# A hybrid layer stack with routed experts: a convolution's filters get two accumulator banks and both directions per step

## The chip, the core and the metric

The kernel runs on one core of one Trainium2 chip. A core has a matrix engine (TensorE), three engines for elementwise work (VectorE, ScalarE, GpSimd, the last called POOL in the profile), a queue engine that issues transfers (SyncE, SP) and 16 transfer (DMA) engines between main memory and the on-chip buffer. Products go into eight accumulator banks of 128 x 512 float32. The metric is device time in microseconds (us) for one launch; shorter is better.

## The reference, cut to what matters

The reference runs three layers on 256 tokens of width 1024. The first has a three-part mixer; the second has latent attention; the third mixes with a long convolution. After each mixer stands a layer of routed experts: each token goes to 2 experts, 32 experts of inner width 512 in the first layer, 16 of width 256 in the second and third. The long convolution's filters depend on no token, only on weights:

```
hdn = jnp.sin(f3.astype(f32) * (hdn @ w3.astype(f32) + b3.astype(f32)))
h = (hdn @ w4.astype(f32)).reshape(L, HYENA_ORDER, 2, D_MODEL)
...
h = h * decay[:, None, None, :]
return h / (jnp.sum(jnp.abs(h), axis=0, keepdims=True) + EPS)
...
k2 = jnp.concatenate([h_fwd, jnp.zeros((1, D), jnp.float32), h_bwd[:0:-1]], axis=0)
k_f = jnp.fft.rfft(k2, axis=0)
```

For each of 2 orders and 1024 channels there is a forward and a backward filter of 256 taps, each divided by the sum of its absolute values. Their joint spectrum (real part, imaginary part and one Nyquist row) is what the third layer uses.

## The kernel before

One program holds all layers; each engine has its own instruction list (`sync_program`, `tensor_program`, `vector_program`, `scalar_program`, `pool_program`), and engines wait for each other on counting semaphores. `t.wait_ge(*at(...))` is such a wait on a named event, `done(...)` raises one. An engine works its list in order.

**Experts.** `experts(layer, behind)` goes through the experts in pairs, 16 pairs in layer "one" and 8 in each of the others. A pair's products on TensorE are, in this order: gate, up (both line 749), the row transposes for the next pair (`turn_rows`), in even pairs the slot products of later pairs, the transposes of the gated activations ("act"), and the two halves of the down product (line 785). Rows of tokens are gathered by POOL with an indirect transfer. VectorE scales the down product into one of three row buffers, `y_rows[pr % 3]`, and POOL scatters that buffer to main memory, where the rows are added up at the end of the layer. VectorE therefore waits for the scatter of three pairs before.

**Weights.** SyncE loads weights into five slots of 2 MB in turn, and each load waits until TensorE has spent the slot's last occupant. In layer "one" a pair needs six slots (gate, up and down, for each of two experts), in the others three.

**Banks.** `take` hands out banks 0 to 6 in turn, and `hold(7, ...)` names bank 7. Either one waits until the bank's last tile has been read (`drained`).

**Filters.** They are worked out during the experts of layer "one". `filters()` is a generator on each of TensorE, VectorE, ScalarE and POOL, and the pair loop calls it five times a pair on each engine (`step()`): on TensorE twice after the up product, once after the row transposes and slot products, once after the act transposes and once after the down product. Six steps are empty, three make the hidden layers. Then come four quarters of 256 channels, two orders each, eight steps for a turn (q, o). All of a turn's products use bank 7, one after another:

1. taps of the forward side (`"taps"`): hidden layer times last weights; VectorE multiplies by the decay into `hf`, ScalarE takes the absolute value into `ab`;
2. sums of the forward side: ones times `ab`; VectorE adds a small constant, takes the reciprocal and scales `hf`;
3. and 4. the same for the backward side, `hb`; afterwards VectorE makes the sum `ab` and the difference `hf` of both sides, with the event `both_sides`;
5. an empty step;
6. real part: Fourier matrix times `ab`; 7. imaginary part, times `hf`; 8. the Nyquist row. VectorE copies each out, and POOL writes it to main memory.

So 6 + 3 + 8 x 8 = 73 of the 80 steps of the layer hold filter steps.

Of the kernel before, what the change touches and what calls it, by code (L numbers as in the profile page):

```python
# [14 lines left out]
P = 128  # L15
# [99 lines left out]
class Board:  # L115
# [19 lines left out]
    def done(self, name, *events):  # L135
        return self.raised(name, 1, events)
# [30 lines left out]
def build(nc, a, out, marks):  # L167
    ctx = ExitStack()
    with ctx:
# [126 lines left out]
        hidden, turns, f_small = spare_cut(0, TOKENS), spare_cut(256, TOKENS), spare_cut(512, 208)  # L296
        hf, hb, ab = spare_cut(720, TT, QW), spare_cut(1232, TT, QW), spare_cut(1744, TT, QW)
        norm_r, f_imag, f_nyquist = spare_cut(2256, QW), spare_cut(2512, TT, QW), spare_cut(3024, QW)[0:1, :]
        f_real = filter_out[:, 0:2 * QW].rearrange("p (i c) -> p i c", i=TT)
# [61 lines left out]
        def expert_views(layer):  # L361
            n_grp, per, ff = EXPERTS[layer][0:3]
            n_exp, n_ft = n_grp * per, ff // P
            m = {"n_exp": n_exp, "n_ft": n_ft, "ff": ff, "pairs": n_exp // 2}
            m["logits"] = cut(440, TT, n_grp + n_exp)
            m["chosen"], m["place"], m["beyond"] = cut(520, TT, n_exp), cut(600, TT, n_exp), cut(680, TT, n_exp)
            m["table"] = cut(760, TT, n_exp, 3)
            m["comb"] = m["table"][:, :, :, 2]
            m["slot_w"] = cut(960, 16)
            m["hot"] = [cut(1000 + 512 * j, TT, 4, PLACES) for j in range(2)]  # L370
            m["rows"] = [cut(2024 + D * j, D) for j in range(2)]
            m["picked"] = [cut(4072 + D * j, KD, P) for j in range(2)]
            m["scatter"] = cut(6120, TT, P)
            m["gated"] = [cut(6376 + 512 * j, ff) for j in range(2)]
            m["act_cols"] = [cut(7400 + 512 * j, n_ft, P) for j in range(2)]
            m["y_rows"] = [cut(8424 + D * j, D) for j in range(3)]
            m["y_in"] = [cut(2024, 2, D), h_rows[:, :, :]]
            return m
# [171 lines left out]
        def tensor_program(e):  # L550
            t = Queue(e, board)
            holder, turn = [None] * 8, [0]

# [7 lines left out]
            def take(*tile):  # L561
                turn[0] += 1
                return hold((turn[0] - 1) % 7, *tile)

# [82 lines left out]
            def filters():  # L647
# [13 lines left out]
                for q in range(4):  # L661
                    for o in range(2):
                        half = halves64[o]
                        for side in range(2):
                            c0 = side * D + q * QW
                            b = hold(7, "taps", q, o, side)
                            for i in range(TT):
                                made = products(b[:, i * QW:(i + 1) * QW], [(hidden[half, i * P:(i + 1) * P], last_w[half, c0:c0 + QW])])
                            made.then_inc(*done(T, ("filled", "taps", q, o, side)))
                            yield  # L670
                            b = hold(7, "sums", q, o, side)
                            t.wait_ge(*at("absolute", q, o, side))
                            products(b[:, 0:QW], [(ones[:, :], ab[:, i, :]) for i in range(TT)]
                                     ).then_inc(*done(T, ("filled", "sums", q, o, side)))
                            yield
                        yield
                        t.wait_ge(*at("both_sides", q, o))
                        b = hold(7, "real", q, o)
                        for ft in range(TT):
                            made = products(b[:, ft * QW:(ft + 1) * QW],  # L680
                                            [(f_ahead[:, i, ft * P:(ft + 1) * P], ab[:, i, :]) for i in range(TT)])
                        made.then_inc(*done(T, ("filled", "real", q, o)))
                        yield
                        b = hold(7, "imag", q, o)
                        for ft in range(TT):
                            made = products(b[:, ft * QW:(ft + 1) * QW],
                                            [(f_ahead[:, i, TOKENS + ft * P:TOKENS + (ft + 1) * P], hf[:, i, :]) for i in range(TT)])
                        made.then_inc(*done(T, ("filled", "imag", q, o)))
                        yield
                        b = hold(7, "nyquist", q, o)  # L690
                        products(b[0:1, 0:QW], [(f_ahead[:, i, TOKENS:TOKENS + 1], ab[:, i, :]) for i in range(TT)]
                                 ).then_inc(*done(T, ("filled", "nyquist", q, o)))
                        yield

            def experts(layer, behind):
# [29 lines left out]
                def put_back(pr):  # L725
                    t.wait_ge(*at("drained", "scatter", layer))
                    for i in range(TT):
                        for half in range(2):
                            hs = slice(half * BANK, (half + 1) * BANK)
                            b = take("back", layer, half, i)  # L730
                            t.wait_ge(*at("drained", "down", layer, pr, half))
                            products(b[:, :], [(scatter[:, i, :], m["y_rows"][pr % 3][:, hs])]
                                     ).then_inc(*done(T, ("filled", "back", layer, half, i)))
# [301 lines left out]
            normed_cols(1, h_rows, router("one"))  # L1035
            t.wait_ge(*at("places"))
            experts("one", filters())
            rest("one")

# [107 lines left out]
        def vector_program(e):  # L1147
# [96 lines left out]
            def filters():  # L1244
# [17 lines left out]
                for q in range(4):  # L1262
                    v.wait_ge(*at("quarter", q))
                    decay, skip = decays[q % 2], skips[q % 2]
                    for o in range(2):
                        for side, dst in ((0, hf), (1, hb)):
                            v.wait_ge(*at("filled", "taps", q, o, side))
                            tt(dst, bank_of["taps", q, o, side][:, :].rearrange("p (i c) -> p i c", i=TT), decay, ALU.mult
                               ).then_inc(*done(V, ("drained", "taps", q, o, side)))
                            yield  # L1270
                            v.wait_ge(*at("filled", "sums", q, o, side))
# [5 lines left out]
                            tt(dst, dst, norm_r.unsqueeze(1).to_broadcast([P, TT, QW]), ALU.mult).then_inc(*done(V))  # L1277
                            yield
                        own()
# [4 lines left out]
                        tt(hf, hf, hb, ALU.subtract).then_inc(*done(V, ("both_sides", q, o)))  # L1284
                        yield
                        v.wait_ge(*at("filled", "real", q, o))
                        if (q, o) != (0, 0):
                            v.wait_ge(*at("kept", "real", *((0, q) if o else (1, q - 1))))
                        copy(f_real, bank_of["real", q, o][:, :].rearrange("p (i c) -> p i c", i=TT)).then_inc(*done(V, ("drained", "real", q, o)))
                        yield  # L1290
                        v.wait_ge(*at("filled", "imag", q, o))
# [12 lines left out]
            def experts(layer, behind):  # L1304
# [126 lines left out]
                for pr in range(pairs):  # L1431
# [23 lines left out]
                    v.wait_ge(*at("slot_w", layer, pr // 2))  # L1455
                    if pr >= 3:
                        v.wait_ge(*at("scattered", layer, pr - 3))
                    for half in range(2):
                        hs = slice(half * BANK, (half + 1) * BANK)
                        v.wait_ge(*at("filled", "down", layer, pr, half))  # L1460
                        stt(m["y_rows"][pr % 3][:, hs], bank_of["down", layer, pr, half][:, :], m["slot_w"][:, pr:pr + 1],
                            gates_row[:, 1, hs], ALU.mult, ALU.mult).then_inc(*done(V, ("drained", "down", layer, pr, half)))
# [457 lines left out]
        def scalar_program(e):  # L1920
# [58 lines left out]
            def filters():  # L1979
# [6 lines left out]
                for q in range(4):  # L1986
                    for o in range(2):
                        for side, dst in ((0, hf), (1, hb)):
                            s.wait_ge(*at("drained", "taps", q, o, side))
                            act(ab, dst, ACT.Abs).then_inc(*done(A, ("absolute", q, o, side)))  # L1990
                            yield
                            yield
                        for _ in range(4):
                            yield
# [279 lines left out]
        def pool_program(e):  # L2274
# [35 lines left out]
            def experts(layer, behind):  # L2310
# [11 lines left out]
                def scatter(pr):  # L2322
                    for half in range(2):
                        g.wait_ge(*at("drained", "down", layer, pr, half))
                    nc.gpsimd.indirect_dma_start(
                        y_kept[layer], bass.IndirectOffsetOnAxis(scatter_ids[:, pr:pr + 1], 0), m["y_rows"][pr % 3], None,
                        bounds_check=2 * TOKENS - 1, oob_is_err=False).then_inc(*landed(f"scattered{pr % 3}", ("scattered", layer, pr)))

# [13 lines left out]
                for _ in behind:  # L2342
                    pass
                for pr in range(max(0, pairs - 4), pairs - 1):
                    g.wait_ge(*at("scattered", layer, pr))
# [5 lines left out]
            def filters():  # L2351
# [20 lines left out]
                for q in range(4):  # L2372
                    for o in range(2):
                        for _ in range(8):
                            yield
# [172 lines left out]
```

## Time and profile before

| | us |
|---|---|
| median of 3 runs | 1671.48 |
| lowest and highest of these | 1669.35, 1679.6 |
| the profiled execution, its time | 1680.98 |
| the profiled execution, its span | 1679.2 |
| TensorE matmul busy in it | 1380.3 (82%) |

The span reaches from the first instruction to the last. The rows further below are of the profiled execution, and their times count from its start. The layer-one experts run from about 405 to 960 us. Matmul rows of float32 come in passes, so that one product of the program is two matmuls in a row's count.

### The profile page before, as it was taken

What the parts mean: (1) busy time and instruction counts of PE and PEld (TensorE: products, weight loads), DVE (VectorE), ACT (ScalarE), POOL (GpSimd) and SP (SyncE); (2) the same over time, 40 slices, a digit from 0 to 9 for tenths busy, and PEclk for the clock granted to TensorE, in tenths of its full rate; (3) what the DMA queues carried; (4) which work ended last, traced back from release to release, by engine and by line L of the source; (5) the groups of instructions that cost most, each with busy time, mean ns of one, the idle gap of its engine ahead of it and who ended that gap; (6) DMA issues with size and microseconds to landing.
All of it is one profiled execution on the core that took longest, in us unless ns stands there. A gap on an engine that the chain in (4) does not pass through costs nothing.

```text
span 1679.2 us, 14920 instructions
## 1 busy us (share of the span) xinstructions
PE 1380.3 (82%) x6050; PEld 682.1 (41%) x6050; DVE 548.4 (33%) x1225; ACT 274.8 (16%) x581; POOL 169.2 (10%) x218
## 2 busy tenths in 40 slices
PE   2899789986889989889889577887776998886776
PEld 0444335744324334333343133343222885553222
DVE  0213443523134332333322225323213335523212
ACT  2200542102011010100110133211111111111110
POOL 2000100000201101010011003101010002201100
PEclk9899897775989999999989888987999899987998
DMA  9944793642999999899999927954999511744996
GB/s 297 351 153 163 269 368 109 208 193 98 335 419 391 383 391 394 354 419 411 409 370 377 397 84 297 361 194 142 369 371 380 184 54 35 234 170 165 370 370 217
DMA packets 150651, 472.53 MB, mean 281 GB/s; under 512 B 13163, under 2 KB 79086, under 8 KB 131656
## 3 DMA queue, kind: packets, MB, share of 16 engines
q1 hardware_dynamic: 133784, 429.22, 67.1%
q0 software_dynamic: 15584, 38.76, 7.0%
q10 hardware_dynamic: 1200, 3.43, 0.5%
q8 instruction: 52, 0.85, 0.2%
q14 instruction: 31, 0.25, 0.0%
HBM read 467.70 MB, written 29.96 MB: 296 GB/s over the span
## 4 chain that ended last, share of the span: by engine, by line
PE 64%; DMA 14%; DVE 11%; SPq 5%; ACT 3%; issue 2%; DVEq 0%; POOL 0%; ACTq 0%
PE bank L567 27%; PE bank L749 16%; PE bank L785 8%; DMA weights<-in_w 6%; SPq L164 5%; DMA weights<-in_moe_w_up 5%; PE bank L572 4%; PE bank L901 4%; PE bank L641 3%; DMA weights<-in_w_mod 2%; PE bank L910 2%; DVE x L1417 1%; DVE spare L1275 1%; DVE small L1166 1%; DVE work L1156 1%
## 5 line engine op out<-in xcount | busy, mean ns | idle before, releaser
L749 PE MATMUL bank<-weights,work 128*64 128x512 f32 x1536 | 385.1, 631 | 55.8 <-DMA weights<-in_moe_w_up 39.1
L749 PEld LDWEIGHTS bank<-weights,work 128*64 128x64 f32 x1536 | 120.4, 145 | 307.7 <-issue 229.6
L785 PE MATMUL bank<-weights,work 128*64 128x512 f32 x768 | 179.3, 617 | 23.8 <-ACT work L2024 17.2
L572 PE MATMUL bank<-ident,work 128*128 128x128 f32 x582 | 98.0, 309 | 55.2 <-DVE work L1156 22.5
L567 PE MATMUL bank<-work 64*128 64x128 f32 (+9 forms) x808 | 117.9, 322 | 10.9 <-DVE work L1699 3.4
L572 PEld LDWEIGHTS bank<-ident,work 128*128 128x128 f32 x582 | 75.6, 175 | 101.9 <-issue 34.1
L785 PEld LDWEIGHTS bank<-weights,work 128*64 128x64 f32 x768 | 59.2, 142 | 126.0 <-issue 126.0
L567 PEld LDWEIGHTS bank<-work 128*64 128x64 f32 (+2 forms) x808 | 73.2, 185 | 56.5 <-issue 29.0
L1160 DVE SCALAR_TENSOR_TENSOR work<-bank,work,gates_row 128x512 f32<-128x512 f32 x64 | 48.0, 751 | 139.8 <-PE bank L785 139.8
L2013 ACT ACTIVATE work<-bank 128x512 f32<-128x512 f32 (+1 forms) x32 | 15.7, 491 | 446.3 <-PE bank L749 446.3
L1438 DVE TENSOR_TENSOR work<-bank,work 128x512 f32<-128x512 f32 x16 | 11.1, 692 | 232.7 <-PE bank L749 232.7
L567 PE MATMUL bank<-h_cols,weights 128*128 128x256 f32 x384 | 84.7, 384 | 1.3 <-DVE h_cols L1157 1.3
L567 PEld LDWEIGHTS bank<-h_cols,weights 128*128 128x128 f32 x384 | 74.0, 193 | 12.0 <-issue 1.7
L567 PE MATMUL bank<-weights,h_cols 128*128 128x512 f32 (+1 forms) x160 | 70.5, 602 | 2.5 <-DVE spare L1746 1.3
L567 PE MATMUL bank<-weights,work 128*128 128x512 f32 (+1 forms) x152 | 67.6, 594 | 4.2 <-DVE work L1777 3.7
L901 PE MATMUL bank<-weights,h_cols 128*128 128x512 f32 x160 | 70.4, 595 | 0.0
L1939 ACT ACTIVATE work<-bank,affine 128x128 f32<-128x128 f32 (+1 forms) x132 | 50.2, 459 | 120.3 <-PE bank L572 120.3
L641 PE MATMUL bank<-weights,c_rep 128*32 128x512 f32 x512 | 65.6, 633 | 0.0
L1441 DVE TENSOR_TENSOR work<-bank,work 128x256 f32<-128x256 f32 x16 | 6.8, 425 | 169.3 <-ACT work L2013 169.3
L567 PE MATMUL bank<-spare,work 128*128 128x256 f32 (+1 forms) x160 | 44.6, 423 | 18.7 <-DVE spare L1284 15.2
L1157 DVE TENSOR_SCALAR work<-bank,affine 128x128 f32<-128x128 f32 (+1 forms) x132 | 45.4, 405 | 21.1 <-PE bank L572 21.1
L572 PE MATMUL bank<-ident,h_rows 128*128 128x128 f32 x100 | 24.1, 419 | 34.4 <-ACT h_rows L1959 33.1
(296 smaller groups left out, 1337.0 us busy)
## 6 DMA issues: line engine op xcount, KB each, us to landing
weights<-in_w SPq DMA_DIRECT2D x96, 2048.0 KB, 14.1
weights<-in_ada_w SPq DMA_DIRECT2D x24, 2048.0 KB, 8.1
weights<-in_moe_w_gate SPq DMA_DIRECT2D x32, 1024.0 KB, 13.0
weights<-in_moe_w_up SPq DMA_DIRECT2D x32, 1024.0 KB, 14.2
weights<-in_moe_w_down SPq DMA_DIRECT2D x32, 1024.0 KB, 11.1
weights<-in_w_mod SPq DMA_DIRECT2D x12, 2048.0 KB, 11.1
weights<-in_hy_w_in SPq DMA_DIRECT2D x6, 2048.0 KB, 20.6
weights<-in_w_in SPq DMA_DIRECT2D x5, 2048.0 KB, 22.1
```

The costliest lines, as they stand in the source:

```text
L164: return self.engine.dma_start(out, in_)
L567: made = nc.tensor.matmul(out_ap, l, r, start=start and n == 0, stop=stop and n == len(pairs) - 1, skip_group_check=loose)
L572: return nc.tensor.transpose(out_ap, in_ap, ident[0:in_ap.shape[0], 0:in_ap.shape[0]])
L641: made = nc.tensor.matmul(banks[7][32 * j:32 * j + 32, :], rep[:, k0 + k, :], ws[:, k, j * BANK:(j + 1) * BANK], start=k0 + k == 0, stop=k ...
L749: made = nc.tensor.matmul(b[halves64[c], 0:width], cols[c][:, k, :], ws[:, k, :], start=k == 0, stop=k == KD - 1, skip_group_check=True)
L785: made = nc.tensor.matmul(b[halves64[c], :], m["act_cols"][j][:, ft, halves64[c]], wd[c][:, ft, hs], start=ft == 0, stop=ft == n_ft - 1, s ...
L901: made = nc.tensor.matmul(b[:, :], h_cols[:, k, i * P:(i + 1) * P], ws[:, k, :], start=k == 0, stop=k == KD - 1)
L910: made = nc.tensor.matmul(b[:, 0:hi - lo], ctx_cols[:, k, i * P:(i + 1) * P], ws[:, k, lo - c0:hi - c0], start=k == 0, stop=k == KD - 1)
L1156: return nc.vector.tensor_scalar(out_ap, p, s1, None, op0)
L1157: return nc.vector.tensor_scalar(out_ap, p, s1, s2, op0, op1)
L1160: return nc.vector.scalar_tensor_tensor(out=out_ap, in0=p, scalar=s, in1=q, op0=op0, op1=op1)
L1939: made = act(dst[:, k0 + k, :], bv[:, k, :], ACT.Identity, scale=affine[:, n, 1, k0 + k:k0 + k + 1], bias=affine[:, n, 0, k0 + k:k0 + k + 1])
```

## The change

- Filters use two banks: side 0 of taps and sums, real and Nyquist in bank 6, side 1 and imag in bank 7. While the experts of layer "one" run, `take` hands out six banks in place of seven.
- A turn has five steps in place of eight: taps of both sides; sums of both sides; an empty step; real and imag; Nyquist. With the 6 + 3 steps ahead, 49 of the layer's 80 steps hold filter steps. VectorE, ScalarE and POOL follow the same count.
- The absolute values of the backward side go into a buffer of their own, `ab_back`. It takes the place of the third row buffer: `y_rows` has two buffers in all three layers, and VectorE waits for the scatter of two pairs before.

Buffers and banks:

```
+        ab_back = cut(10472, TT, QW)
...
-            m["y_rows"] = [cut(8424 + D * j, D) for j in range(3)]
+            m["y_rows"] = [cut(8424 + D * j, D) for j in range(2)]
...
             def take(*tile):
                 turn[0] += 1
-                return hold((turn[0] - 1) % 7, *tile)
+                return hold((turn[0] - 1) % shared[0], *tile)
```

TensorE, one turn of the filters:

```
                         for side in range(2):
                             c0 = side * D + q * QW
-                            b = hold(7, "taps", q, o, side)
+                            b = hold(6 + side, "taps", q, o, side)
                             for i in range(TT):
                                 made = products(b[:, i * QW:(i + 1) * QW], [(hidden[half, i * P:(i + 1) * P], last_w[half, c0:c0 + QW])])
                             made.then_inc(*done(T, ("filled", "taps", q, o, side)))
-                            yield
-                            b = hold(7, "sums", q, o, side)
+                        yield
+                        for side, taps in ((0, ab), (1, ab_back)):
+                            b = hold(6 + side, "sums", q, o, side)
                             t.wait_ge(*at("absolute", q, o, side))
-                            products(b[:, 0:QW], [(ones[:, :], ab[:, i, :]) for i in range(TT)]
+                            products(b[:, 0:QW], [(ones[:, :], taps[:, i, :]) for i in range(TT)]
                                      ).then_inc(*done(T, ("filled", "sums", q, o, side)))
-                            yield
+                        yield
                         yield
                         t.wait_ge(*at("both_sides", q, o))
-                        b = hold(7, "real", q, o)
...
+                        for bank, kind, taps, at_ in ((6, "real", ab, 0), (7, "imag", hf, TOKENS)):
+                            b = hold(bank, kind, q, o)
+                            for ft in range(TT):
+                                made = products(b[:, ft * QW:(ft + 1) * QW],
+                                                [(f_ahead[:, i, at_ + ft * P:at_ + (ft + 1) * P], taps[:, i, :]) for i in range(TT)])
+                            made.then_inc(*done(T, ("filled", kind, q, o)))
                         yield
...
-                        b = hold(7, "nyquist", q, o)
+                        b = hold(6, "nyquist", q, o)
...
+            shared[0] = 6
             experts("one", filters())
+            shared[0] = 7
```

VectorE, one turn of the filters:

```
-                            yield
+                        yield
+                        for side, dst in ((0, hf), (1, hb)):
+                            own()
                             v.wait_ge(*at("filled", "sums", q, o, side))
...
                             tt(dst, dst, norm_r.unsqueeze(1).to_broadcast([P, TT, QW]), ALU.mult).then_inc(*done(V))
-                            yield
...
                         tt(hf, hf, hb, ALU.subtract).then_inc(*done(V, ("both_sides", q, o)))
                         yield
+                        yield
                         v.wait_ge(*at("filled", "real", q, o))
...
-                        yield
                         v.wait_ge(*at("filled", "imag", q, o))
```

VectorE, the experts:

```
-                    if pr >= 3:
-                        v.wait_ge(*at("scattered", layer, pr - 3))
+                    if pr >= 2:
+                        v.wait_ge(*at("scattered", layer, pr - 2))
```

ScalarE, one turn:

```
-                        for side, dst in ((0, hf), (1, hb)):
+                        for side, dst, taps in ((0, hf, ab), (1, hb, ab_back)):
                             s.wait_ge(*at("drained", "taps", q, o, side))
-                            act(ab, dst, ACT.Abs).then_inc(*done(A, ("absolute", q, o, side)))
-                            yield
-                            yield
-                        for _ in range(4):
+                            act(taps, dst, ACT.Abs).then_inc(*done(A, ("absolute", q, o, side)))
+                        for _ in range(5):
                             yield
```

POOL, one turn:

```
-                        for _ in range(8):
+                        for _ in range(5):
                             yield
```

## Rows read from the trace of the kernel before

**Rows 1.** The page, the span in 40 slices: transfer engines, tenths busy.

```profile
DMA  9944793642999999899999927954999511744996
```

**Rows 2.** Stretches (us): time; busy per engine (instructions); PEclk granted clock, DMA share, GB/s.

```profile
471.86:509.83 37.97, 33.22 (x140) 13.23 (x141) 12.85 (x26) 4.26 (x9) 3.04 (x3) 0.86 1.01 422
...
746.17:777.41 31.24, 28.43 (x140) 11.57 (x141) 10.14 (x20) 3.85 (x8) 2.81 (x4) 1.00 1.01 418
...
912.73:946.32 33.59, 23.10 (x102) 7.94 (x103) 2.19 (x3) 2.48 (x4) 2.38 (x4) 0.95 1.02 422
sum 474.46, PE 420.37 PEld 178.31 DVE 144.47 ACT 47.20 POOL 47.26; mean PE 30.03 PEld 12.74 DVE 10.32 ACT 3.37 POOL 3.38
```

**Rows 3.** The transfer view of the stretch 471.86 to 946.32 us.

```profile
DMA packets 28678, 186.57 MB, mean 393 GB/s; under 512 B 4958, under 2 KB 4962, under 8 KB 21216
```

**Rows 4.** TensorE's groups, 471.86 to 946.32: busy, mean ns | idle before.

```profile
L749 PE MATMUL bank<-weights,work 128*64 128x512 f32 x896 | 208.7, 603 | 10.9 <-DMA weights<-in_w 10.9
...
L567 PE MATMUL bank<-spare,work 128*128 128x256 f32 x128 | 36.4, 434 | 16.8 <-DVE spare L1284 15.2 <-DVE filter_out L1289 1.6
...
L567 PE MATMUL bank<-spare,ones 128*128 128x256 f32 x64 | 21.6, 469 | 13.4 <-ACT spare L1990 13.4
L567 PE MATMUL bank<-work,spare 64*128 64x256 f32 x64 | 18.5, 410 | 1.6 <-DVE spare L1156 1.0 <-DVE spare L1301 0.5
L567 PE MATMUL bank<-spare,work 128*1 128x256 f32 x32 | 8.2, 378 | 1.9 <-DVE spare L1294 1.9
```

**Rows 5.** Timeline of TensorE around pair 1's end: start, us, what.

```profile
480.54 1.13 PE L567 MATMUL bank<-work,spare 64*128 64x256 f32 x4
...
491.93 8.78 PE L749 MATMUL bank<-weights,work 128*64 128x512 f32 x30 [2.39 <-DMA weights<-in_w]
```

**Rows 6.** The chain of work that ended last, in pair 4: start, us, what.

```profile
564.25 1.07 PE bank L567 x4
...
565.35 0.44 DVE spare L1156
...
565.81 1.76 DVE spare L1275
...
567.59 0.70 DVE spare L1277
...
570.39 3.31 PE bank L567 x8
```

**Rows 7.** Timeline of TensorE in pair 4.

```profile
549.47 14.78 PE L749 MATMUL bank<-weights,work 128*64 128x512 f32 x64
...
565.14 1.05 PE L572 MATMUL bank<-ident,work 128*128 128x128 f32 x8
...
573.50 1.00 PE L572 MATMUL bank<-ident,work 128*128 128x128 f32 x4
574.49 1.99 PE L567 MATMUL bank<-spare,work 128*128 128x256 f32 x8
576.41 7.09 PE L785 MATMUL bank<-weights,work 128*64 128x512 f32 x32
```

**Rows 8.** Timeline of TensorE in pair 7; in brackets the idle before.

```profile
653.58 13.95 PE L749 MATMUL bank<-weights,work 128*64 128x512 f32 x64
...
677.59 3.78 PE L567 MATMUL bank<-spare,work 128*128 128x256 f32 x8 [5.04 <-DVE spare L1284]
681.30 8.18 PE L785 MATMUL bank<-weights,work 128*64 128x512 f32 x32
```

**Rows 9.** The stretch of pair 7's real product, columns as in rows 2.

```profile
677.60:681.40 3.80, 3.80 (x10) 2.62 (x12) 0.00 (x0) 0.00 (x0) 0.00 (x0) 0.50 0.97 414
```

**Rows 10.** Scatters of layer one; TensorE's timeline in the second layer's pairs.

```profile
DMA to landing us min/median/max: 7.1/8.6/27.2
...
1191.63 3.65 PE L785 MATMUL bank<-weights,work 128*64 128x512 f32 x16 [0.56 <-ACT work L2024]
...
1229.79 3.65 PE L785 MATMUL bank<-weights,work 128*64 128x512 f32 x16 [0.57 <-ACT work L2024]
```

More of the change, by code:

```diff
@@ L551, in tensor_program @@
             t = Queue(e, board)
-            holder, turn = [None] * 8, [0]
+            holder, turn, shared = [None] * 8, [0], [7]
             def hold(i, *tile):
@@ L674, in filters @@
                                      ).then_inc(*done(T, ("filled", "sums", q, o, side)))
-                            yield
+                        yield
                         yield
                         t.wait_ge(*at("both_sides", q, o))
-                        b = hold(7, "real", q, o)
-                        for ft in range(TT):
-                            made = products(b[:, ft * QW:(ft + 1) * QW],
-                                            [(f_ahead[:, i, ft * P:(ft + 1) * P], ab[:, i, :]) for i in range(TT)])
@@ L682, in filters @@
-                        made.then_inc(*done(T, ("filled", "real", q, o)))
-                        yield
[L684 to L688, printed above, removed]
-                        yield
@@ L731, in put_back @@
                             t.wait_ge(*at("drained", "down", layer, pr, half))
-                            products(b[:, :], [(scatter[:, i, :], m["y_rows"][pr % 3][:, hs])]
+                            products(b[:, :], [(scatter[:, i, :], m["y_rows"][pr % 2][:, hs])]
                                      ).then_inc(*done(T, ("filled", "back", layer, half, i)))
@@ L1269, in filters @@
                                ).then_inc(*done(V, ("drained", "taps", q, o, side)))
-                            yield
+                        yield
+                        for side, dst in ((0, hf), (1, hb)):
+                            own()
                             v.wait_ge(*at("filled", "sums", q, o, side))
@@ L1277, in filters @@
                             tt(dst, dst, norm_r.unsqueeze(1).to_broadcast([P, TT, QW]), ALU.mult).then_inc(*done(V))
-                            yield
                         own()
@@ L1285, in filters @@
                         yield
+                        yield
                         v.wait_ge(*at("filled", "real", q, o))
@@ L1289, in filters @@
                         copy(f_real, bank_of["real", q, o][:, :].rearrange("p (i c) -> p i c", i=TT)).then_inc(*done(V, ("drained", "real", q, o)))
-                        yield
                         v.wait_ge(*at("filled", "imag", q, o))
@@ L1460, in experts @@
                         v.wait_ge(*at("filled", "down", layer, pr, half))
-                        stt(m["y_rows"][pr % 3][:, hs], bank_of["down", layer, pr, half][:, :], m["slot_w"][:, pr:pr + 1],
+                        stt(m["y_rows"][pr % 2][:, hs], bank_of["down", layer, pr, half][:, :], m["slot_w"][:, pr:pr + 1],
                             gates_row[:, 1, hs], ALU.mult, ALU.mult).then_inc(*done(V, ("drained", "down", layer, pr, half)))
@@ L1987, in filters @@
                     for o in range(2):
-                        for side, dst in ((0, hf), (1, hb)):
+                        for side, dst, taps in ((0, hf, ab), (1, hb, ab_back)):
                             s.wait_ge(*at("drained", "taps", q, o, side))
-                            act(ab, dst, ACT.Abs).then_inc(*done(A, ("absolute", q, o, side)))
-                            yield
-                            yield
-                        for _ in range(4):
+                            act(taps, dst, ACT.Abs).then_inc(*done(A, ("absolute", q, o, side)))
+                        for _ in range(5):
                             yield
@@ L2325, in scatter @@
                     nc.gpsimd.indirect_dma_start(
-                        y_kept[layer], bass.IndirectOffsetOnAxis(scatter_ids[:, pr:pr + 1], 0), m["y_rows"][pr % 3], None,
-                        bounds_check=2 * TOKENS - 1, oob_is_err=False).then_inc(*landed(f"scattered{pr % 3}", ("scattered", layer, pr)))
+                        y_kept[layer], bass.IndirectOffsetOnAxis(scatter_ids[:, pr:pr + 1], 0), m["y_rows"][pr % 2], None,
+                        bounds_check=2 * TOKENS - 1, oob_is_err=False).then_inc(*landed(f"scattered{pr % 2}", ("scattered", layer, pr)))
                 g.wait_ge(*at("zeroed_rows", layer))
@@ L2343, in experts @@
                     pass
-                for pr in range(max(0, pairs - 4), pairs - 1):
+                for pr in range(max(0, pairs - 3), pairs - 1):
                     g.wait_ge(*at("scattered", layer, pr))
```

## The prediction

> **What bounds the kernel now.** I read the page first, by slices, for the stage in which the changed code runs: it is the first expert layer, slices 10 to 22, and there the transfer engines stand at 9 tenths nearly throughout [rows 1]. TensorE is busy there too, so neither share alone tells what a microsecond of either is worth. For that I cut the stage at the start of each pair's down product, because the pair of experts is its period: the chain of work that ended last gives the 14 starts from pair 1 (471.86) to pair 15 (946.32), and the view by stretches gives each interval [rows 2]. All 14 take 474.46 us, 33.9 us a pair. Where the transfers run without a gap (share 1.01, 418 GB/s) a pair takes 31.24 us; over the whole stretch 186.57 MB at 422 GB/s, the rate of the fullest rows, would take 442 us [rows 2, 3]. So the stage is only 32 us above its transfers, and it pays for work in two ways: TensorE work added to a pair that leaves transfer gaps costs its full length, and TensorE work removed from a pair at the transfer floor gives back nothing. The loads can't be moved ahead: five weight slots, six loads a pair, and each load waits until TensorE has spent a slot.
>
> TensorE's own idle time in the stretch is small: 10.9 us before the gate and up products, for weights, and 16.8, 13.4, 1.6 and 1.9 us before the four groups of filter products (real and imag, sums, taps, Nyquist), for results of VectorE and ScalarE [rows 4]. These 33.7 us are what the change can hope to take away.
>
> **The change, part by part.**
>
> *Step count and phase.* The expert loop calls the filter generator five times a pair on each engine: twice after the up product, once after the next pair's row transposes, once after the act transposes, once after the down product. Before, a (quarter, order) turn takes eight of these steps, so it drifts through the pair. Six idle steps and three of the hidden layers come first, so the first taps are the tenth step, the last of pair 1; the trace agrees, they start at 480.54, straight after that pair's down product [rows 5]. After the change a turn takes exactly five steps, so every turn stands alike: taps of both sides after a down product; sums of both sides after the next up product; an empty step; real and imag after the row transposes; Nyquist after the act transposes. Eight turns fill pairs 2 to 9, and pairs 10 to 15 have no filter work. Matmuls and VectorE instructions stay the same in number.
>
> *The wait on both_sides.* This is the term that decides. In the chain, the second side's sums end at 565.32, and real starts at 570.39: in between VectorE does the add, the 1.76 us reciprocal, the scaling, skip, memset, sum and difference [rows 6], 5.0 us for one side. The first side's add, reciprocal and scaling (0.44, 1.76 and 0.70 with three gaps of 0.02: 3.0 us) used to lie a step or two earlier; now both sides' sums are made together, and VectorE starts the first only then. Let T be the end of the up product. Sums 0 end at T+1.1, so both_sides comes at T+1.1+3.0+5.0 = T+9.1. TensorE meanwhile has sums (2.1) and eight transposes (1.05) [rows 7], in even pairs also a few slot products. It idles from about T+3.2 to T+9.1, 5.9 us, and a little less in even pairs: some 44 us in eight pairs, where the old phases met such a wait in four turns for 15.2 us in all [rows 4]. While TensorE waits there, its act transposes and down product, and through them the next two weight loads, are queued behind it.
>
> *The clock.* After a 5.04 us idle of just this kind, real took 3.78 us instead of 1.99 and the down product 8.18 instead of 7.09 [rows 7, 8]; the granted clock was 0.50 over real, the lower of the two levels, 1.2 GHz [rows 9]. That is 2.9 us. In the turn of [rows 6] transposes and slot products stood in part of the wait, and real took 3.31 (1.3 us more). The new idle is longer than both, so I take 2.9; the ends are 0 and 3.8 (0.9 more for a slow start of gate and up, 14.78 in [rows 7] against 13.95 in [rows 8]).
>
> *A filter pair, down start to down start:* down 7.1 [rows 7], taps 2 x 1.07 = 2.1 (as many products as a side's sums, [rows 6]), gate and up 13.95 [rows 8], up to both_sides 9.1, real and imag 2 x 1.99 = 4.0, act 1.0 [rows 7], Nyquist 1.0 (again as many as a side's sums; it covers ScalarE's copy of act): 38.2 us, with the clock 41.1. The taps cost nothing if weights for up are late; in a pair this long they aren't, since six loads need about 31. The seven intervals from down 2 to down 9 take 7 x 41.1 = 288 us (267 to 294). In the interval 1 to 2 up waits for weights as now (its matmuls go on at 491.93 and end at 500.71 [rows 5]), 28.9 us after down 1 started; then 9.1+4.0+1.0+1.0+2.9 = 18.0: 47 us (44 to 48) against 37.97 now.
>
> *The pairs without filters.* TensorE would need some 26 us, so transfers set the six intervals from down 9 to down 15. 31.24 us is a row with filter writes; without their 0.5 MB at 418 GB/s it is 30.0, which I keep to 31. The last one carries the returned rows and took 33.59 [rows 2]: 5 x 30.5 + 33.6 = 186. The first ones find slots loaded during the long pairs and may take some 9 us less together; I take 180 (176 to 190).
>
> *Sum:* 47+288+180 = 515 against 474.5: +40 us; ends 44+267+176 = 487 (+13) and 48+294+190 = 532 (+58). Outside this stretch nothing changes.
>
> *Edits that cost nothing, and their cover.* The two ABS, each into a buffer of its own: ScalarE does them under the gate product; uncovered, some 0.7 us a turn by the nearest row of the same size, VectorE's scaling in [rows 6]. The copies of real, imag and Nyquist: VectorE does them under the products of imag, act and down; uncovered, 0.7 again. Six shared banks in place of seven: the take that reuses a bank always finds one whose reader finished before TensorE gets there (for the second down bank it is the gate or up bank, read before act could be made), so 0; a reader that is late would cost its 0.7 us a pair, 11 us in all. Two row buffers in place of three: VectorE's read of the down product now waits for the scatter of two pairs earlier, and behind it stand the next taps and the gated product, which TensorE needs. Scatters in this layer land in 7.1 to 27.2 us; two pairs are 62 us or more here, 38.2 in a small layer [rows 10], less a down product, so 0 in both. On the POOL queue the spectrum writes go ahead of the same pair's scatter, three short issues. The wait for a spectrum buffer to be written out has most of a pair, 30 us; a gain is excluded for the banks and the row buffers, of which there are only fewer, and that of the ABS, whose waits take 13.4 us now [rows 4], is in the sum already, since the pair was built up without them.
>
> The Trainium skill, page "Perfetto Trace Analysis", section "Matmuls", tells to rotate independent matmul groups through different PSUM banks so that the evacuation of one overlaps the next group's products. By that rule the 33.7 us of waits would shrink, which is rival 1. The trace speaks against it in part: the largest wait, 15.2 us on both_sides, is no wait for a bank but for a result.
>
> **Rivals.**
> 1. *The banks were the cost (faster).* All 33.7 us of TensorE waits before filter products go, and the transfers let it be used down to 442 us: -32 at most; with the transfers' gaps half filled, -16: 1655. For it: the two-sided steps halve the ABS waits (13.4). Against: both_sides has 8 us of VectorE work behind 3 us of TensorE cover. It decides if that wait in the filter pairs stays below about 1 us.
> 2. *The transfers hide it (no change).* If up's weights came late in filter pairs anyway, the new idle would lie in time now lost to weights, and the six light pairs would give back the rest: 1671, 1660 to 1680. The page "SBUF — State Buffer" of the Trainium skill, section "A bandwidth-pool intuition that's wrong (but worth ruling out)", calls HBM almost always the end-to-end bottleneck, and by that this rival would be the likely one. Against it: only 10.9 us of weight waits stand in the stretch [rows 4], a quarter of 44.
> 3. *The row buffers add a wait (slower, elsewhere).* 12 pairs of the two small layers and 14 large ones would wait for scatters: at 2 us each, +52 with nothing else: 1723. It decides where a landing exceeds two pairs; the longest row, 27.2, is below the 38.2 of the small ones.
>
> **How the numbers follow.** The sum is made against the profiled execution, 1680.98 us (its span is 1679.2), which lies 9.5 above the median 1671.48 of the three runs; I carry the difference over: 1671.5+40 = 1711. Chances: forecast 0.78, rival 1 0.07, rival 2 0.13, rival 3 0.02. The forecast's own ends are 1684 and 1729. The forecast's own ends hold nine tenths of its 0.78, about 0.70; to reach 8 in 10 the range goes on down through the upper half of rival 2 and the little between, to 1670, and leaves out rival 1 and the rest: 1670 to 1729. About 1% (17 us) is what a measurement here can tell from no change: the forecast lies under it in about 0.07, so slower 0.73, same 0.19, faster 0.08.
>
> **What would show it.** Right: in pairs 2 to 9 TensorE idles 5 to 6 us before real on VectorE's difference, the granted clock drops there, down starts stand about 41 us apart, transfers fall to about 330 GB/s; pairs 10 to 15 stand 31 us apart at 415 GB/s or more. Wrong: a real that starts within 1 us of the transposes' end, or filter pairs of 34 us; or a VectorE idle on scatters ahead of its down reads (rival 3). If the clock stays up, +20 is the result; if the light pairs run well below 30 us, less than that.

## The result and the profile after

The changed kernel takes 1708.98 us (median of 4 runs, 1704.55 to 1710.87), the kernel before 1673.46 (4 runs): a ratio of 1.0205, 95% interval 1.0166 to 1.0245, so 35.5 us slower. The forecast was 1711. The profiled execution of after took 1708.38 us, span 1706.6; against the profiled one of before (span 1679.2) that is 27.4 us more. The two differences don't agree because the profiled execution of before lay 7.5 us above its median.

The expert stage is slices 10 to 23 of the page now, and the transfer engines that stood at 9 tenths nearly throughout [rows 1] stand at 7 or 8 in seven slices of it:

```profile
DMA  9943792833998788888999945964999520754996
```

The same cut as in [rows 2], from pair 1's down product (468.18) to pair 15's (972.28); columns: time, busy per engine (instructions), granted clock, DMA share, GB/s:

```profile
468.18:512.21 44.03, 36.73 (x160) 17.46 (x160) 16.45 (x31) 4.38 (x9) 3.79 (x4) 0.88 1.00 419
512.21:550.75 38.54, 32.18 (x145) 15.38 (x144) 14.65 (x23) 3.96 (x8) 4.34 (x6) 0.91 0.84 342
550.75:590.49 39.74, 33.96 (x161) 16.75 (x160) 15.60 (x28) 3.96 (x8) 5.06 (x6) 0.91 0.87 350
590.49:629.15 38.66, 32.29 (x146) 15.41 (x145) 14.65 (x23) 3.96 (x8) 4.32 (x6) 0.91 0.85 343
...
786.15:812.04 25.89, 24.02 (x126) 8.96 (x125) 4.93 (x13) 2.70 (x6) 3.00 (x4) 1.00 0.77 302
812.04:845.16 33.12, 27.04 (x108) 9.51 (x109) 3.56 (x7) 2.59 (x6) 2.29 (x3) 0.90 1.02 421
...
937.94:972.28 34.34, 24.65 (x102) 8.30 (x103) 2.19 (x3) 1.58 (x3) 2.11 (x3) 0.92 1.01 417
sum 504.10, PE 419.71 PEld 184.20 DVE 144.17 ACT 46.82 POOL 45.97; mean PE 29.98 PEld 13.16 DVE 10.30 ACT 3.34 POOL 3.28
```

TensorE's busy time is that of before (419.71 us against 420.37), and the stretch is 29.6 us longer (504.10 against 474.46). So the whole difference of the two profiled executions lies here, and it is waiting. By intervals, against [rows 2]: 6.1 us more from pair 1 to 2, 37.6 more in the seven from pair 2 to 9, 14.0 less in the six behind. So the filter pairs take 38.5 to 40 us, with the transfers down at about 345 GB/s, and the pairs without filters win back only 14 us, as all but the first of them are at the transfers' rate again (416 to 421 GB/s). Before, the filter work was spread over more pairs. The groups of TensorE in this stretch, with the idle time ahead of each behind the second bar, as in [rows 4]:

```profile
L746 PE MATMUL bank<-weights,work 128*64 128x512 f32 x896 | 213.4, 618 | 23.8 <-DMA weights<-in_w 23.8
...
L568 PE MATMUL bank<-spare,work 128*128 128x256 f32 x128 | 45.9, 535 | 48.6 <-DVE spare L1284 48.6
...
L568 PE MATMUL bank<-work,spare 64*128 64x256 f32 x64 | 15.9, 389 | 0.0
L568 PE MATMUL bank<-spare,ones 128*128 128x256 f32 x32 | 9.0, 405 | 0.0
L568 PE MATMUL bank<-work,ones 128*128 128x256 f32 x32 | 8.2, 379 | 0.0
L568 PE MATMUL bank<-spare,work 128*1 128x256 f32 x32 | 8.2, 378 | 0.0
```

The reader sees an exchange: the waits before sums, taps and Nyquist are gone (13.4, 1.6 and 1.9 us before), and the wait before real and imag has grown from 16.8 to 48.6 us, all of it on line 1284, VectorE's difference of the two sides. Weight waits have doubled (10.9 to 23.8), and 22.3 of the 23.8 us lie behind 786.15, in the pairs at the transfers' rate. The chain of waits shows what lies in one such wait, pair 3 (start, us, what):

```profile
535.10 1.08 PE bank L568 x4
...
536.27 0.44 DVE spare L1155
...
536.74 1.76 DVE spare L1276
...
538.52 0.70 DVE spare L1278
...
539.25 0.43 DVE spare L1155
...
539.71 1.76 DVE spare L1276
...
541.49 0.70 DVE spare L1278
...
542.22 0.41 DVE spare L1280
...
543.55 0.70 DVE spare L1284
...
544.29 5.14 PE bank L568 x16
```

From the end of the up product (535.10) to real (544.29) it is 9.2 us. The first side's add, reciprocal and scaling (536.27 to 539.23) are 3.0 of them. Both sides' add, reciprocal and scaling now stand in one row behind the first side's sums, where [rows 6] has one side's. TensorE's timeline of pairs 3 and 4, in brackets the idle before; gate and up (559.69) run through without a wait for weights:

```profile
544.29 5.14 PE L568 MATMUL bank<-spare,work 128*128 128x256 f32 x16 [6.36 <-DVE spare L1284]
...
550.75 7.09 PE L782 MATMUL bank<-weights,work 128*64 128x512 f32 x32
...
559.69 13.95 PE L746 MATMUL bank<-weights,work 128*64 128x512 f32 x64
...
582.83 6.34 PE L568 MATMUL bank<-spare,work 128*128 128x256 f32 x16 [5.78 <-DVE spare L1284]
...
590.49 7.09 PE L782 MATMUL bank<-weights,work 128*64 128x512 f32 x32
```

### The profile page after: what moved, and what is told of

It reads as the page before. It is cut to its first block, busy times and chain, and to the rows that moved or that the text cites. A ratio compares the mean times of both kernels' runs of the same rounds, so it can differ in the third digit from the quotient of the medians.

```text
span 1706.6 us, 14942 instructions
## 1 busy us (share of the span) xinstructions
PE 1376.8 (81%) x6050; PEld 684.0 (40%) x6050; DVE 549.0 (32%) x1225; ACT 275.1 (16%) x581; POOL 168.0 (10%) x218
## 4 chain that ended last, share of the span: by engine, by line
PE 63%; DMA 14%; DVE 12%; SPq 5%; ACT 3%; issue 2%; DVEq 0%; ACTq 0%
PE bank L568 26%; PE bank L746 16%; PE bank L782 7%; DMA weights<-in_w 7%; SPq L164 5%; DMA weights<-in_moe_w_up 5%; PE bank L573 4%; PE bank L898 4%; PE bank L642 3%; DMA weights<-in_w_mod 2%; PE bank L907 2%; DVE spare L1276 2%; DVE x L1417 1%; DVE spare L1278 1%; DVE small L1165 1%
## 5 line engine op out<-in xcount | busy, mean ns | idle before, releaser
L568 PE MATMUL bank<-work 64*128 64x128 f32 (+9 forms) x808 | 114.4, 307 | 12.0 <-DVE work L1699 4.5
L568 PE MATMUL bank<-spare,work 128*128 128x256 f32 (+1 forms) x160 | 54.1, 504 | 48.6 <-DVE spare L1284 48.6
L568 PEld LDWEIGHTS bank<-work 128*64 128x64 f32 (+2 forms) x808 | 69.1, 172 | 57.1 <-issue 27.5
L568 PEld LDWEIGHTS bank<-spare,work 128*128 128x128 f32 (+1 forms) x160 | 37.2, 242 | 60.7 <-DVE spare L1284 49.7
## 6 DMA issues: line engine op xcount, KB each, us to landing
weights<-in_w SPq DMA_DIRECT2D x96, 2048.0 KB, 13.4
```

Source lines behind the costliest of these rows:

```text
L568: made = nc.tensor.matmul(out_ap, l, r, start=start and n == 0, stop=stop and n == len(pairs) - 1, skip_group_check=loose)
```

## The experiments

The theory is that the change costs time because its five-step turn puts the wait on `both_sides` at the same, badly covered place of every pair. The rivals: fewer banks or row buffers hold the experts up; or pressing the filters into eight pairs leaves the transfers idle, wherever in the pair the steps stand. Ratios are to the kernel before, run beside each; differences "to after" are between medians.

**The buffers alone.** The kernel before with six shared banks in layer "one" and two row buffers, filters as they were:

```
-            m["y_rows"] = [cut(8424 + D * j, D) for j in range(3)]
+            m["y_rows"] = [cut(8424 + D * j, D) for j in range(2)]
...
+            shared[0] = 6
             experts("one", filters())
+            shared[0] = 7
...
-                    if pr >= 3:
-                        v.wait_ge(*at("scattered", layer, pr - 3))
+                    if pr >= 2:
+                        v.wait_ge(*at("scattered", layer, pr - 2))
```

> The kernel before with the buffer part of the change alone: six shared banks in the first expert layer, two row buffers in all three, filters still on one bank in eight steps. Theory (the wait on both_sides, met in every pair, is the cost): 0 us, a ratio within 0.5% of the kernel before. Rival (fewer banks or row buffers hold the experts up): +15 to +36 us, with TensorE or VectorE idle on a bank's reader or on a scatter.

Measured: 1677.11 us, ratio 1.0015 (0.9992 to 1.0038). The filter waits are those of before, real and imag as in [rows 4] and sums 2 us more; its groups of TensorE:

```profile
L567 PE MATMUL bank<-spare,work 128*128 128x256 f32 x128 | 37.7, 445 | 17.0 <-DVE spare L1286 15.1 <-DVE filter_out L1291 1.9
...
L567 PE MATMUL bank<-spare,ones 128*128 128x256 f32 x64 | 20.0, 439 | 15.4 <-ACT spare L1992 15.4
```

No wait on a scatter stands among VectorE's. Rival 3 and the rival of too few shared banks are out, up to the 0.4% of the interval's end.

**The phase moved by four steps.** The changed kernel with four more empty steps behind the hidden layers, on each of the four engines:

```
+                for _ in range(4):
+                    yield
                 t.wait_ge(*at("hidden", 2))
```

> The changed kernel with four more empty steps after the hidden layers, so that a turn's taps come after the act transposes, its sums after the down product and real and imag after the next up product: the same five steps a turn, the same banks, and VectorE's 8 us between sums and real lie under gate and up (14 us). Theory (the exposed wait): the idle before real goes from 48.6 us to under 5, filter pairs from 39.1 to 31.5 to 33 us, and the time to about 1655 us (1645 to 1668), below the kernel before. Rival (work pressed into eight pairs leaves transfers idle, wherever it stands): 1690 us or more. Rival (the banks): unchanged at 1709.

Measured: 1652.02 us, ratio 0.9857 (0.9815 to 0.9900), 57 us less than after and faster than the kernel before by 1.4%. Its groups of TensorE show no wait before real and imag, and they take 29.8 us in place of 45.9. Its timeline shows them straight behind up, and 32.47 us from one down product to the next; the stretch shows transfers at 416 GB/s in a pair that holds a whole turn:

```profile
L568 PE MATMUL bank<-spare,work 128*128 128x256 f32 x128 | 29.8, 386 | 0.0
```

```profile
559.51 3.72 PE L568 MATMUL bank<-spare,work 128*128 128x256 f32 x16
...
568.10 7.09 PE L784 MATMUL bank<-weights,work 128*64 128x512 f32 x32
...
600.57 7.09 PE L784 MATMUL bank<-weights,work 128*64 128x512 f32 x32
```

```profile
568.10:600.57 32.47, 31.96 (x146) 14.42 (x145) 14.46 (x24) 3.99 (x9) 7.00 (x10) 1.00 1.01 416
```

The filters are as crowded here as in the changed kernel, so crowding by itself is not what cost the time. The 14 intervals take 451.06 us (469.28 to 920.34), and 186.58 MB in them are 414 GB/s: 9 us above the 442 us of the transfers.

**The wait made longer.** The changed kernel with one more reciprocal for each side:

```
                             own()
+                            recip(norm_twice, norm_r).then_inc(*done(V))
+                            own()
                             recip(norm_r, norm_r).then_inc(*done(V))
```

> The changed kernel with one more reciprocal of the same size on VectorE for each side, its result unused: 16 x 1.77 us in the path from sums to both_sides. Theory: all of it is exposed, the idle before real grows from 48.6 to about 77 us and the time by 28 us (25 to 34). Rival (transfers or another engine set the filter pairs): 0 to 8 us.

Measured: 1734.56 us, ratio 1.0348 (1.0306 to 1.0391), 25.6 us more than after. The idle before real and imag is 77.2 us, 28.6 more, and the two down products in its timeline are 42.16 us apart, 3.5 more than the 38.66 of the same pair of after (590.49 to 629.15):

```profile
L569 PE MATMUL bank<-spare,work 128*128 128x256 f32 x128 | 46.5, 541 | 77.2 <-DVE spare L1287 77.2
```

```profile
604.64 7.09 PE L783 MATMUL bank<-weights,work 128*64 128x512 f32 x32
...
646.80 7.09 PE L783 MATMUL bank<-weights,work 128*64 128x512 f32 x32
```

Nothing hides a microsecond of VectorE in this place: the idle grows by all that was added, the launch by 25.6 of the 28.3 us.

**TensorE kept busy during the wait.** The changed kernel with 11 products ahead of the wait, whose result the real product overwrites:

```
+                        t.wait_ge(*at("drained", "sums", q, o, 0))
+                        for _ in range(11):
+                            products(banks[6][:, 0:QW], [(f_ahead[:, 0, 0:P], f_ahead[:, 0, 0:QW])])
                         t.wait_ge(*at("both_sides", q, o))
```

> The changed kernel with 11 products of 256 columns on TensorE, 0.48 us each, ahead of the wait for both_sides, their result overwritten: TensorE is busy during 5.3 of the 5.8 to 6.4 us. If the slow clock after the idle is a cost of its own, real and imag go from 5.1 to 6.4 us back to 3.9 and the time falls by about 14 us (8 to 16). Rival (the clock's cost is not from this idle, or is made up elsewhere): 0, or up to 5 us slower.

Measured: 1691.83 us, ratio 1.0084 (1.0055 to 1.0114), 17 us less than after. Real and imag take 3.72 us after a 1.62 us idle, and the granted clock stays at 1.00 (2.4 GHz) over the whole pair (timeline; stretch):

```profile
544.89 3.72 PE L568 MATMUL bank<-spare,work 128*128 128x256 f32 x16 [1.62 <-DVE spare L1287]
```

```profile
549.93:587.04 37.11, 36.28 (x183) 18.99 (x182) 15.60 (x28) 3.96 (x8) 4.91 (x6) 1.00 0.90 366
```

So the slow clock after the idle was a cost of its own, 2.0 us a pair (39.1, the mean of the seven intervals from pair 2 to 9 of after, to 37.1), 16 in eight pairs.

**Other phases.** One, two and three more empty steps instead of four, the same edit:

> The changed kernel with one more empty step after the hidden layers: taps straight after the up product, sums in the next step with nothing between, real and imag after the act transposes. Theory (a step costs what its wait sticks out over the TensorE work ahead of it): the absolute values are now exposed too, about 2.2 us in each of eight pairs, and both_sides stays exposed by some 5 us behind transposes: 1715 to 1732 us, slower than the changed kernel. Rival (any shift of the phase helps, because pair 2 is spared): 1700 or less.

> The changed kernel with two more empty steps: taps after the up product, sums after the row transposes, real and imag after the down product. Theory: the absolute values stick out by about 1 us over the transposes, both_sides is covered by act transposes and the down product (8 us against 8): idle before real under 2 us a pair, filter pairs 33 to 35 us, the time 1655 to 1672 us. Rival (real must come after gate and up, the longest cover): 1685 or more.

> The changed kernel with three more empty steps: taps after the row transposes, sums after the act transposes, real and imag straight after the next up product. Theory: both_sides is hidden by down, gate and up, the absolute values stick out by 1 to 2 us over the act transposes: idle before real 0, filter pairs 33 to 35 us, the time 1655 to 1672 us, a little above the shift by four. Rival (the ABS wait is as dear as the one on both_sides): 1690 or more.

| more empty steps | sums come after | real comes after | idle before real, imag (us) | median (us) | ratio, 95% interval |
|---|---|---|---|---|---|
| 0 (after) | up | row transposes | 48.6 | 1708.98 | 1.0205 (1.0166 to 1.0245) |
| 1 | up, taps | act transposes | 44.5 | 1709.44 | 1.0243 (1.0217 to 1.0270) |
| 2 | row transposes | down | 0.0 | 1654.97 | 0.9891 (0.9857 to 0.9925) |
| 3 | act transposes | up | 0.0 | 1657.73 | 0.9928 (0.9902 to 0.9954) |
| 4 | down | up | 0.0 | 1652.02 | 0.9857 (0.9815 to 0.9900) |

The groups of TensorE of the shift by one and by two, from which the column of idle times is read (the shift by three has the same line as that by two):

```profile
L568 PE MATMUL bank<-spare,work 128*128 128x256 f32 x128 | 47.2, 548 | 44.5 <-DVE spare L1288 44.5
...
L568 PE MATMUL bank<-spare,ones 128*128 128x256 f32 x32 | 8.8, 398 | 5.7 <-DVE spare L1271 3.0 <-ACT spare L1996 2.7
```

```profile
L568 PE MATMUL bank<-spare,work 128*128 128x256 f32 x128 | 29.8, 386 | 0.0
```

The shifts by two and by three came out at or near the lower end of their expectations, and the rival that real must come after gate and up fell. The shift by one missed its expectation on the good side, and its rival too: 1709 us, where the theory had 1715 to 1732 and the rival 1700 or less. The wait before the sums stands at 5.7 us over all eight pairs (3.0 put down to VectorE's decay product, L1271, 2.7 to ABS, L1996) where 2.2 us in each were expected. In pair 4 the trace shows why: VectorE starts the first side's decay product at 571.48, while TensorE makes the second side's taps until 572.23; the ABS of the first side (572.20 to 572.83) is what sticks out, and TensorE's idle is 0.74 us. The Trainium skill's rule to rotate independent matmul groups through different banks ("Perfetto Trace Analysis", section "Matmuls") does not settle these runs by itself: the same two banks give 1652 to 1658 us in three phases and 1709 in two. Whether one bank would do as well in those phases was not tried, so what the second bank is worth stays open.

## Why the prediction was right

*The bound.* Right: TensorE's busy time is unchanged, and the stage became longer by idle time that the transfers did not hide. Rival 2 asked for weight waits in the filter pairs; there were none from pair 2's down product to pair 9's, and 22.3 us came in the light pairs instead.

*Step count and phase.* Right, and shown by moving the phase alone: 1709 against 1652.

*The wait on both_sides.* Forecast T+9.1 and 44 us idle in eight pairs; measured T+9.2 and 48.6. A longer VectorE path adds its whole length (28.6 us of idle for 28.3 of reciprocals). By that, about half of each idle of 5.8 to 6.4 us is the first side's 3.0 us, which the change moved behind the sums (an estimate from the chain of pair 3; no run moves them back).

*The clock.* The mechanism was right, the size too big: 2.9 us a pair forecast, 2.0 measured by filling the idle. The row it was taken from [rows 8] had the slow clock reach into the down product (8.18 us); in after every filter pair's down product from pair 2 on ran at 7.09, and only real and imag were slow, 5.14 to 6.36 against 3.72. The step that sized it, a longer idle costs at least as much, does not hold: idles of 5.8 to 6.4 us cost less here than the one of 5.04.

*The filter pairs.* 41.1 forecast, 39.1 measured (273.94 us from 512.21 to 786.15, seven intervals): 0.9 of the 2.0 us is the clock. Most of the rest is that real and imag in one row need 3.72 and not 2 x 1.99, and the act transposes 0.60 and not the 1.00 of a row that ran partly at the slow clock. The interval 1 to 2 took 44.0 against 47.

*The pairs without filters.* 180 us forecast, 186.1 measured. The first was short, 25.89 us, as its weights were there already, but the next took 33.12: the catch-up was given back to the transfers at once. Of the some 9 us that the forecast thought possible it took off 6; none of that was to be had.

*The sum.* +40 forecast and +29.6 in the trace. That the median came within 2 us of 1711 is partly luck: the stretch was forecast 11 us too long (515 against 504.10), and the profiled execution of before, from which the sum was made, was 7.5 us slower than the median of before, so the medians moved by 35.5 where the profiled executions moved by 27.4.

*The edits at nothing.* Right: for the banks and row buffers by the run with the buffers alone, for ABS and the copies by the 0.0 us of idle before sums, taps and Nyquist in the changed kernel.

*Rival 1.* It fell for this kernel: the waits before sums, taps and Nyquist did go, but the wait on both_sides took their place. Its time, 1655, is about what the kernel reaches when that wait is covered. What I had not seen is that this needs two to four more empty steps and nothing else. Four gave the lowest median of all that ran, 1652.02; its interval overlaps that of two.

## What to carry to other kernels

When steps of a side task are put between the steps of a main loop, work out for each step which result it waits for, how long that takes, and what the waiting engine does meanwhile; a turn as long as the loop's period repeats its worst wait every time, where a drifting one meets it only sometimes. If the period is locked, choose the phase: the longest chain on another engine (here 8 us on VectorE) belongs under a stretch of the main loop that is at least as long: gate and up (14 us) with three or four more empty steps, the act transposes and the down product (8 us) with two; all three left no idle. Price an idle of some microseconds on TensorE with the slow clock behind it.

## What the runs showed of the hardware

Of two like idles the longer one cost less. In pair 3 TensorE was idle from 537.9 to 544.3 us, in pair 4 from 577.1 to 582.8. Stretches of 1 us (the column before the DMA share is the granted clock):

```profile
540.00:541.00 1.00, 0.00 (x0) 0.00 (x0) 1.00 (x1) 0.00 (x0) 0.00 (x0) 0.69 1.04 442
...
546.00:547.00 1.00, 1.00 (x3) 0.74 (x3) 0.00 (x0) 0.00 (x0) 0.00 (x0) 0.50 0.88 377
547.00:548.00 1.00, 1.00 (x6) 0.89 (x5) 0.26 (x1) 0.00 (x0) 0.00 (x0) 0.90 1.08 459
```

```profile
581.00:582.00 1.00, 0.00 (x0) 0.00 (x0) 0.96 (x3) 0.00 (x0) 0.00 (x0) 0.67 0.88 377
...
587.00:588.00 1.00, 1.00 (x4) 0.82 (x3) 0.34 (x1) 0.00 (x0) 0.63 (x2) 0.50 1.00 426
588.00:589.00 1.00, 1.00 (x5) 0.77 (x5) 0.00 (x0) 0.00 (x0) 0.39 (x1) 0.92 1.04 442
```

In pair 3 the clock fell to the 1.2 GHz level early in the idle and was back some 3 us after work began, so real and imag lost 1.4 us (5.14 against 3.72). In pair 4 it fell late in the idle and was back some 5 us after, and they lost 2.6 (6.34 against 3.72). The filter pairs alternate so from 2 to 9: 6.12 to 6.36 us in the even ones, 5.14 to 5.27 in the odd. What sets the moment at which the clock falls, the runs do not show.
